# An encoder trunk on one core: new order in three sandwich norms and in the last two attention heads

## The chip, the cores and the metric

One core of a Trainium2 chip runs the whole program in one launch. The metric is device time in microseconds (us). Names of engines as in the profile: PE is TensorE, ACT is ScalarE, DVE is VectorE, POOL is GpSimd, SP is SyncE, which only issues loads and stores here.

## The reference, cut to what matters

Two sequences of 256 tokens (512 rows of 1024 features in fp32) pass two layers. Layer 0 mixes tokens with RWKV-7, layer 1 with grouped-query attention (8 query heads, 2 key heads, 128 features each), and after each mixer comes a gated MLP. Each of the four sub-layers ends and the next begins like this:

```python
x = x + g_m * _rmsnorm(out, ng[1])           # first norm: of the sub-layer's output
h = _rmsnorm(x, ng[2]) * (1 + sc_f) + sh_f   # second norm: of the new x, input of the next sub-layer
f = _conv_ffn(h, ...)
...
p = jax.nn.softmax(s, axis=-1)               # attention, for each head
o = einsum('bhgqk,bkhd->bqhgd', p, v); return o.reshape(Bn, T, D) @ w_o
```

## The kernel before

Every engine has its own instruction queue, written by hand, and the queues meet only in semaphores. A fp32 product is made of three single-pass products: each operand is split into a high part and the rest ("low" part), and high x high, high x low and low x high are summed. For a weight piece (128 x 1024) ACT copies the high part (`high`) and POOL subtracts it to get the low part (`low`); for an activation ACT or POOL makes the high part (`h_hi`, `at_hi`) and DVE the low part (`low_input`).

**The output product of a sub-layer.** The 512 token rows are four tiles g = 0..3 of 128 rows; tile g fills the PSUM banks 2g and 2g+1. Weight pieces p run over the inner dimension (8 pieces for attention, 22 for an MLP). `rows_group` is one tile with one piece: six matmuls of 128 x 512. `rows_opening` does pieces 0 and 1 for one tile (twelve matmuls), and `rows_middle` does the rest, its last three pieces in an order that finishes the tiles one after another (`acc_mm` counts finished tiles). The gates `g_m` come as two rows, one for each sequence, made on PE in PSUM (`gate_row`, signal `row_mm`) and copied out by ACT (`row_into`, signal `row_in`). They are made in banks that tiles 1 and 2 then use, so these tiles' openings wait for `row_in`.

**The norms between two sub-layers**, `norms_between(z, ...)`, for z = 0, 1, 2 (after RWKV, after the first MLP, after attention). For each tile:

- `gated_product` (DVE) multiplies the product's two halves with the gate row into `gated_row`, while ACT's `out_rms` squares and sums the same two halves. The two engines swap halves, so that they never read one bank at once (`out_half`, `sq_sum`). DVE adds the two sums, ACT takes the root.
- `residual` (DVE): a reciprocal and one scalar-tensor-tensor give the new x (`x_new`).
- `in_rms` (ACT) squares and sums the new x and takes the root.
- `unit` (DVE) scales x by the reciprocal of that root (`unit_in`), `turn` (PE) transposes the tile to features x tokens (`turned`).
- `affine_out` (ACT, and DVE for features 4 to 7 of the first sequence) applies scale and shift while copying out of PSUM. Sequence q = 0 needs tiles 0 and 1, sequence q = 1 tiles 2 and 3. Then for each k of eight feature blocks POOL (k even) or ACT (k odd) makes the high part and DVE the low part (`moving`), and PE starts the next product (`piece`), whose block k waits for them, and whose first weight piece waits for `low(w.n, 0)` on POOL.

In these norms ACT's queue takes out_rms(0), in_rms(0), out_rms(1), in_rms(1), out_rms(2), in_rms(2), out_rms(3), the split of the first weight piece, four `affine_out`, in_rms(3), the split of the second piece, the rest. DVE's takes gated_product(g), unit(g-1), residual(g), and unit(3) after its four affine copies. There is one `gated_row`, so tile g's product waits for tile g-1's residual. After the last MLP (z = 3) there are only out_rms, gated_product and residual, and a store of each tile.

**Attention's heads.** `heads(j, ...)` does heads 2j and 2j+1: scores (PE), row maximum (DVE), exponentials with their sums (ACT), scaling of the probabilities (DVE, signal `a_p`), their transposes (PE), a copy out of PSUM (ACT), the product with the values (PE, `weighted`), a copy to `att_out` (DVE). heads(0..2) also project the queries of later heads; in heads(3), the last two (heads 6 and 7), nothing is left to project, and PE waits for the softmax. The splits of the first two blocks of `att_out` (`high_input` on ACT, `low_input` on DVE) and the gate column's preparation on DVE (`row_gains`) stand between heads(2) and heads(3), both gate rows on PE behind head 7's scores, and the openings, in the tile order 3, 1, 2, 0, behind the last `weighted`.

Of the kernel before, what the change touches and what calls it, by code (L numbers as in the profile page):

```python
# [21 lines left out]
ALU = mybir.AluOpType  # L22
# [4 lines left out]
D = 1024  # L27
KT = D // P
NSEQ = 2
SEQ = 256  # L30
TOK = NSEQ * SEQ
# [81 lines left out]
def encoder_trunk(nc, xT, x_rows, cT, params, consts, ada_w, proj_w, lora_a, pair_w, gate_w, sel_w, rw_o, at_kv, at_q,  # L113
# [7 lines left out]
    with ctx:  # L121
# [135 lines left out]
        squares = h_in[:, 0:4, 1, :]  # L257
        gated_row = ffs[:, 0:D]
        unit_rows = (quads(ffs[:, D:2 * D]), h_in[:, 4:8, 1, :])
        stats = pend[:].rearrange("p a n q j -> p (a n q j)")  # L260
# [162 lines left out]
        slot_of = lambda p: p % 3  # L423
        out_count = lambda z, g: 2 * NTILE * z + (2 * g if z < 3 else g) + 2
        in_count = lambda z, g: out_count(z, g) + 1
        square_count = lambda z, g: 3 * NTILE * z + (3 if z < 3 else 2) * g + 1

# [109 lines left out]
        def _(pe):  # L537
# [634 lines left out]
            def heads(j, g, ahead, last_head=False):  # L1172

                for s in range(2):
                    h = 2 * j + s
                    pe.wait_ge(a_q, KVH + 1 + h)
                    pe.wait_ge(a_ex, h + 1)
                    for q in range(NSEQ):
                        for b in range(2):
                            o = q * SEQ + b * P  # L1180
                            last = mm(ps[:, 4 + q, b * SEQ:(b + 1) * SEQ], qh[s][:, o:o + P],
                                      kh[:, g, q * SEQ:(q + 1) * SEQ], start=True, stop=True)
                    last.then_inc(a_sc, 1)
                    if s == 1:
                        weighted(h - 1, 0, g, ahead)
                    if ahead:
                        pe.wait_ge(a_o, h + 1)
                        piece(w.n + h + 2, s, ps[:, s, :], h_hi, h_lo)
                    if last_head and s == 1:
                        gate_row(2, 0)  # L1190
                    pe.wait_ge(a_p, h + 1)
                    pe.wait_ge(a_te, h + 1)
                    for q in range(NSEQ):
                        for k in range(2):
                            for b in range(2):
                                o = (k * 2 + b) * P
                                last = tp(ps[:, 6 + q, o:o + P], prob[:, 2 * q + b, k * P:(k + 1) * P], ident)
                    last.then_inc(a_tr, 1)
                if last_head:
                    gate_row(2, 1)  # L1200
                weighted(h, 1, g, ahead)
# [14 lines left out]
            with pe.Fori(0, 2) as j:  # L1216
                heads(j, 0, True)
            heads(2, 1, True)
            heads(3, 1, False, True)
            w.add(QH, 2)  # L1220
            rows_opening(at_hi, at_lo, KT, 3, mixed_out)
            pe.wait_ge(row_in, 5)
            rows_opening(at_hi, at_lo, KT, 1)
            pe.wait_ge(row_in, 6)
# [11 lines left out]
        def _(act):  # L1236
# [45 lines left out]
            def in_rms(z, g):  # L1282

                act.wait_ge(x_new, NTILE * z + g + 1)
                squared(column(2, g), x_tok[:, g])
                act.wait_ge(sq_sum, square_count(z, g) + 2)
                A(column(3, g), column(2, g), ACT.Sqrt, scale=1.0 / D, bias=ct[:, K_EPS:K_EPS + 1]).then_inc(rms, 1)
# [6 lines left out]
            def norms_between(z, l, shift):  # L1294

                for g in range(2):
                    out_rms(z, g)
                    in_rms(z, g)
                out_rms(z, 2)
                in_rms(z, 2)  # L1300
                out_rms(z, 3)
                high(w.n, 0, w.slot[0], free=w.n)
                act.wait_ge(gains_in, 2 * z + 3)
                act.wait_ge(turned, NTILE * z + 2)
                for k in range(4):
                    affine_out(z, l, shift, k, 0)
                in_rms(z, 3)
                high(w.n + 1, 1, w.slot[1])
                act.wait_ge(turned, NTILE * z + 4)
                for k in range(KT):  # L1310
                    affine_out(z, l, shift, k, 1)
                    if k % 2:
                        act.wait_ge(h_act, 12 * z + 4 + k + 1)
                        if k >= 4:
                            act.wait_ge(h_dve, 4 * z + k - 3)
                        A(seqs(h_hi[:, k, :]), h_in[:, k], ACT.Copy).then_inc(h_high_odd, 1)

            w = Pieces()
# [322 lines left out]

            def heads(j, ahead):
                for s in range(2):
# [3 lines left out]
                    for b in range(4):  # L1647
                        last = A(prob[:, b, :], ps[:, 4 + b // 2, (b % 2) * SEQ:(b % 2 + 1) * SEQ], ACT.Exp,
                                 scale=q_scale[s][:, b:b + 1], bias=stat[:, 4 + b:5 + b], accum_out=stat[:, 8 + b:9 + b])
                    last.then_inc(a_ex, 1)  # L1650
                    if s == 1 and ahead:
                        root_of(KVH + h + 1, 0)
# [14 lines left out]
            heads(2, True)  # L1667
            for k in range(2):
                high_input(a_o, 2 + k + 1, at_hi, att_out, k)
            heads(3, False)  # L1670
            w.add(QH, 2)
            for q in range(NSEQ):
                row_into(2, q)
            fetch_root()
# [10 lines left out]
        def _(dve):  # L1685
# [40 lines left out]
            def gated_product(z, g):  # L1726

                dve.wait_ge(acc_mm, NTILE * z + g + 1)
                dve.wait_ge(row_in, 2 * z + g // 2 + 1)
                if g:  # L1730
                    dve.wait_ge(x_new, NTILE * z + g)
                V.tensor_tensor(gated_row[:, TOK:D], ps[:, 2 * g + 1, :], gate_rows[z][g // 2][:, TOK:D],  # L1732
# [6 lines left out]
            def residual(z, g):  # L1739
# [3 lines left out]
                own.wait()  # L1743
                V.scalar_tensor_tensor(x_tok[:, g], gated_row, column(4, g), x_tok[:, g], ALU.mult, ALU.add).then_inc(x_new, 1)

# [9 lines left out]
            def norms_between(z, l, norm, scale_part, shift):  # L1755
# [5 lines left out]
                for g in range(NTILE):  # L1761
                    gated_product(z, g)
                    if g:
                        unit(z, g - 1)
                    residual(z, g)
                dve.wait_ge(turned, NTILE * z + 2)
                for k in range(4, KT):
                    V.tensor_scalar(h_in[:, k, 0, :].rearrange("p (g t) -> p g t", g=2), turned_in(k, 0), gs[:, k, 0:1],
                                    mod[:, (6 * l + shift) * KT + k, 0:1], ALU.mult, ALU.add).then_inc(h_dve, 1)
                unit(z, NTILE - 1)  # L1770
                for k in range(KT):
# [398 lines left out]

            def heads(j, ahead):
                for s in range(2):
# [16 lines left out]
                    if more:  # L2189
                        scales(1 - s, KVH + h + 1)  # L2190
                for s in range(2):
                    h = 2 * j + s
# [6 lines left out]
            with dve.Fori(0, 2) as j:  # L2199
                heads(j, True)  # L2200
                own.loop_end()
            heads(2, True)
            row_gains(1, 1, 2)
            for k in range(2):
                low_input(att_out[:, k, :], at_lo[:, k, :], at_hi[:, k, :])
            heads(3, False)
            for k in range(2, KT):
# [190 lines left out]
```

## Time and profile before

| | |
|---|---|
| median of three runs | 1819.62 us (1817.23 to 1819.96) |
| the profiled execution | 1818.05 us, its span 1816.2 us |
| busy: PE, DVE, ACT, POOL | 89%, 45%, 40%, 31% of the span |
| the three norms, first tile's product to the next sub-layer's first matmul | from 765.67, 1196.05 and 1409.29 us on |
| heads 6 and 7 until attention's output product | 1352.65 to 1376.24 us |

The profile is one execution. Starts are microseconds from the span's start. A timeline merges equal instructions that follow each other ("x4"), and its duration then holds all of them. DVE, ACT and POOL can have the next instruction's start a little before the end of the one in front, since they overlap by some 0.1 us. An idle time in brackets names what released the engine.

### The profile page before, as it was taken

The numbers are of one execution on the slowest core, as the hardware profiler recorded it, in microseconds if no ns is written. First come the engines' busy times: TensorE is split into PE (matmuls) and PEld (weight loads), VectorE is DVE, ScalarE is ACT, GpSimd is POOL, SyncE is SP. The second block draws the span as 40 slices with busy tenths as digits, with TensorE's granted clock in tenths as the row PEclk, the third lists the DMA queues.
The fourth block names the chain that finished last, engine by engine and source line by source line (L and its number), as shares of the span: only waits on it lengthen the run. The fifth ranks groups of instructions, "written<-read, shape, count | busy, mean of one in ns | idle before, by whom it ended". The sixth has DMA issues, their size and how long they took to land.

```text
span 1816.2 us, 43474 instructions
## 1 busy us (share of the span) xinstructions
PE 1619.4 (89%) x19308; PEld 1285.9 (71%) x19308; DVE 820.7 (45%) x1124; ACT 724.0 (40%) x1168; POOL 564.5 (31%) x290
## 2 busy tenths in 40 slices
PE   5999847888898887979999999978979799999998
PEld 2777436777777776857767888866758688888887
DVE  2755556566677653253333440045542544444102
ACT  3422224444444432353343342254653644444312
POOL 0433032212122110333333444423113244444442
PEclk9999969999999999989999999989989899999999
DMA  7231000111111001445754233212111123223331
GB/s 317 91 126 58 19 11 8 32 33 55 52 56 33 29 29 52 184 159 188 265 193 140 89 97 95 93 47 70 35 58 59 47 92 92 92 92 94 103 93 69
DMA packets 45611, 161.12 MB, mean 89 GB/s; under 512 B 3856, under 2 KB 18448, under 8 KB 42640
## 3 DMA queue, kind: packets, MB, share of 16 engines
q1 hardware_dynamic: 45456, 158.75, 25.8%
q8 instruction: 134, 2.20, 0.5%
q14 instruction: 21, 0.17, 0.0%
HBM read 156.64 MB, written 2.10 MB: 87 GB/s over the span
## 4 chain that ended last, share of the span: by engine, by line
PE 79%; DVE 9%; ACT 5%; issue 3%; POOL 1%; DMA 1%; ACTq 0%; SPq 0%; DVEq 0%; POOLq 0%
PE ps L573 16%; PE ps L559 10%; PE ps L560 10%; PE ps L561 10%; PE ps L892 3%; PE ps L720 3%; PE ps L721 3%; PE ps L722 3%; PE ps L639 2%; PE ps L884 2%; PE ps L870 1%; PE ps L735 1%; PE ps L871 1%; ACT h_pad L1270 1%; DVE area L2045 1%
## 5 line engine op out<-in xcount | busy, mean ns | idle before, releaser
L2246 POOL TENSOR_TENSOR split_w<-raw_w,split_w 128x1024 fp32r<-128x1024 f32 x160 | 386.4, 2416 | 738.0 <-ACT split_w L1331 738.0
L1331 ACT ACTIVATE split_w<-raw_w 128x1024 fp32r<-128x1024 f32 x160 | 169.4, 1059 | 464.6 <-PE ps L561 266.8
L559 PE MATMUL ps<-h_hi,split_w 128*128 128x512 f32 x800 | 323.6, 404 | 9.4 <-DVE h_lo_pad L1708 9.4
L560 PE MATMUL ps<-h_lo_pad,split_w 128*128 128x512 f32 x800 | 321.2, 401 | 0.0
L561 PE MATMUL ps<-h_hi,split_w 128*128 128x512 f32 x800 | 318.3, 398 | 0.0
L559 PEld LDWEIGHTS ps<-h_hi,split_w 128*128 128x128 f32 x800 | 153.1, 191 | 61.7 <-issue 19.8
L573 PE MATMUL ps<-split_w,ff_hi 128*128 128x512 f32 x704 | 188.3, 389 | 0.0
L561 PEld LDWEIGHTS ps<-h_hi,split_w 128*128 128x128 f32 x800 | 151.6, 190 | 36.3
L560 PEld LDWEIGHTS ps<-h_lo_pad,split_w 128*128 128x128 f32 x800 | 151.8, 190 | 34.7 <-issue 0.5
L1783 DVE SCALAR_TENSOR_TENSOR ffs<-ffs,fcur 128x512 f32<-128x512 f32 x44 | 81.0, 1840 | 176.5 <-ACT ffs L1364 176.5
L573 PEld LDWEIGHTS ps<-split_w,ff_hi 128*128 128x128 f32 x704 | 132.0, 188 | 27.4
L1732 DVE TENSOR_TENSOR ffs<-ps,sx 128x512 f32<-128x512 f32 x6 | 4.1, 692 | 241.2 <-PE ps L573 240.8
L573 PE MATMUL ps<-split_w,ff_lo 128*128 128x512 f32 x352 | 108.3, 389 | 0.0
L2266 POOL TENSOR_TENSOR split_p<-o_res,split_p 128x1024 fp32r<-128x1024 f32 x24 | 57.9, 2412 | 128.6 <-ACT split_p L1428 128.6
L720 PE MATMUL ps<-x_split,split_p 128*128 128x512 f32 x192 | 78.0, 406 | 18.5 <-DVE x_split L1849 10.1
L1791 DVE TENSOR_TENSOR ffs<-ffs,ps 128x512 f32<-128x512 f32 x44 | 30.3, 688 | 124.4 <-ACT ffs L1368 124.4
L2282 POOL TENSOR_TENSOR h_pad<-h_pad,area 128x512 f32<-128x512 f32 x16 | 21.3, 1350 | 202.2 <-DVE h_pad L1918 202.2
L721 PE MATMUL ps<-x_split,split_p 128*128 128x512 f32 x192 | 77.5, 403 | 0.0
L722 PE MATMUL ps<-x_split,split_p 128*128 128x512 f32 x192 | 77.1, 402 | 0.0
L573 PEld LDWEIGHTS ps<-split_w,ff_lo 128*128 128x128 f32 x352 | 66.1, 188 | 13.7
L892 PE MATMUL ps<-area 64*64 64x64 f32 x2048 | 69.6, 219 | 6.5 <-issue 6.4
L1849 DVE TENSOR_TENSOR x_split<-area,x_split 128x512 fp32r<-128x512 f32 x24 | 53.0, 2209 | 45.3 <-ACT x_split L1430 45.3
(287 smaller groups left out, 2925.5 us busy)
## 6 DMA issues: line engine op xcount, KB each, us to landing
raw_w<-in_ffn_up SPq DMA_DIRECT2D x88, 512.0 KB, 3.5
raw_w<-in_ffn_down SPq DMA_DIRECT2D x44, 512.0 KB, 3.5
late_b<-in_ada_w SPq DMA_DIRECT2D x7, 2048.0 KB, 8.0
late_a<-in_ada_w SPq DMA_DIRECT2D x7, 2048.0 KB, 9.9
o_res<-in_proj_w SPq DMA_DIRECT2D x24, 512.0 KB, 3.5
area<-in_ada_w SPq DMA_DIRECT2D x12, 1024.0 KB, 6.1
area<-in_ada_w SPq DMA_DIRECT2D x4, 2048.0 KB, 21.6
raw_w<-in_rw_o SPq DMA_DIRECT2D x8, 512.0 KB, 4.2
```

Source lines behind the costliest of these rows:

```text
L559: mm(bank, wh[:, o:o + P], hi[:, k], start=(k == 0), stop=False)
L560: mm(bank, wh[:, o:o + P], lo[:, k], start=False, stop=False)
L561: last = mm(bank, wl[:, o:o + P], hi[:, k], start=False, stop=(k == KT - 1))
L573: last = mm(ps[:, 2 * g + x, :], act_[:, p, g * P:(g + 1) * P], w_[:, x * TOK:(x + 1) * TOK], start=(p == 0 and n == 0), stop=(p == total ...
L720: mm(ps[:, m, :], wh[:, o:o + P], xh, start=(k == 0), stop=False)
L721: mm(ps[:, m, :], wh[:, o:o + P], xl, start=False, stop=False)
L722: last = mm(ps[:, m, :], wl[:, o:o + P], xh, start=False, stop=(k == KT - 1))
L892: last = mm(ps[lo:hi, 2 + n, c * C:(c + 1) * C], xc[lo:hi, n, c, :], mt[lo:hi, n, c, :], start=True, stop=True)
L1331: A(split_w[:, s, 0], raw_w[:, r], ACT.Copy).then_inc(w_hi, 1)
L1783: own(V.scalar_tensor_tensor(seqs(conv[s]), u_pad[s][:, :, 0:SEQ], fcur[:, s, 0:1], seqs(conv[s]), ALU.mult, ALU.add))
L2246: G.tensor_tensor(split_w[:, s, 1], raw_w[:, r], split_w[:, s, 0].bitcast(F32), ALU.subtract).then_inc(w_lo, 1)
L2266: G.tensor_tensor(split_p[:, n % 2, 1], raw_p[:, n % NRAW, :], split_p[:, n % 2, 0].bitcast(F32), ALU.subtract).then_inc(proj_lo, 1)
```

## The change

It has two parts.

**Norms.** On ACT the order becomes out_rms(0), out_rms(1), in_rms(0), out_rms(2), in_rms(1), out_rms(3), in_rms(2), one `affine_out`, in_rms(3), one `affine_out`, the split of the first weight piece, the two other `affine_out`; the split of the second weight piece moves in between the q = 1 blocks k = 3 and k = 4. On DVE residual(g) goes ahead of unit(g-1), and unit(3) goes ahead of the four affine copies. `gated_row` becomes two buffers used in turn (the second lies where `unit_rows[0]` was, which moves to `o_res`), and tile g's product waits for the residual of tile g-2 only. The counts that the waits use are rewritten for the new order.

**Attention.** `row_gains` moves ahead of heads(2). In heads(3) PE makes the first gate row behind head 6's scores instead of behind head 7's, and at head 7, behind `weighted` of head 6, it does the opening of tile 1; the openings behind the last `weighted` are then 3, 2, 0. ACT's copy of the first gate row and its two splits of `att_out` come behind head 6's exponentials, DVE's two low parts behind head 6's probabilities.

```diff
-        gated_row = ffs[:, 0:D]
-        unit_rows = (quads(ffs[:, D:2 * D]), h_in[:, 4:8, 1, :])
+        gated_rows = (ffs[:, 0:D], ffs[:, D:2 * D])
+        unit_rows = (o_res[:, 0:4, SEQ:TOK], h_in[:, 4:8, 1, :])
...
+        unit_count = lambda z, g: 3 * NTILE * z + min(3 * g + 4, 3 * NTILE - 1) + 1
...
# TensorE, heads
-                    if last_head and s == 1:
+                    if last_head and s == 0:
+                        pe.wait_ge(a_rt, KVH + QH)
                         gate_row(2, 0)
+                    elif last_head:
+                        pe.wait_ge(row_in, 5)
+                        rows_opening(at_hi, at_lo, KT, 1, mixed_out)
                     pe.wait_ge(a_p, h + 1)
...
+            w.add(QH, 2)
             heads(3, 1, False, True)
-            w.add(QH, 2)
-            rows_opening(at_hi, at_lo, KT, 3, mixed_out)
-            pe.wait_ge(row_in, 5)
-            rows_opening(at_hi, at_lo, KT, 1)
+            rows_opening(at_hi, at_lo, KT, 3)
             pe.wait_ge(row_in, 6)
             rows_opening(at_hi, at_lo, KT, 2)
...
# ScalarE, norms_between
-                for g in range(2):
+                out_rms(z, 0)
+                for g in range(1, NTILE):
                     out_rms(z, g)
-                    in_rms(z, g)
-                out_rms(z, 2)
-                in_rms(z, 2)
-                out_rms(z, 3)
-                high(w.n, 0, w.slot[0], free=w.n)
+                    in_rms(z, g - 1)
                 act.wait_ge(gains_in, 2 * z + 3)
                 act.wait_ge(turned, NTILE * z + 2)
-                for k in range(4):
+                affine_out(z, l, shift, 0, 0)
+                in_rms(z, 3)
+                affine_out(z, l, shift, 1, 0)
+                high(w.n, 0, w.slot[0], free=w.n)
+                for k in range(2, 4):
                     affine_out(z, l, shift, k, 0)
-                in_rms(z, 3)
-                high(w.n + 1, 1, w.slot[1])
...
+                    if k == 3:
+                        high(w.n + 1, 1, w.slot[1])
...
# ScalarE, heads
+                    if last_head and s == 0:
+                        row_into(2, 0)
+                        for k in range(2):
+                            high_input(a_o, 2 + k + 1, at_hi, att_out, k)
...
-            for k in range(2):
-                high_input(a_o, 2 + k + 1, at_hi, att_out, k)
-            heads(3, False)
+            heads(3, False, True)
             w.add(QH, 2)
-            for q in range(NSEQ):
-                row_into(2, q)
+            row_into(2, 1)
...
# VectorE, norms_between
-                if g:
-                    dve.wait_ge(x_new, NTILE * z + g)
+                if g > 1:
+                    dve.wait_ge(x_new, NTILE * z + g - 1)
+                gated_row = gated_rows[g % 2]
...
                     gated_product(z, g)
+                    residual(z, g)
                     if g:
                         unit(z, g - 1)
-                    residual(z, g)
+                unit(z, NTILE - 1)
                 dve.wait_ge(turned, NTILE * z + 2)
...
-                unit(z, NTILE - 1)
...
# VectorE, heads
+                    if last_head and s == 0:
+                        for k in range(2):
+                            low_input(att_out[:, k, :], at_lo[:, k, :], at_hi[:, k, :])
...
+            row_gains(1, 1, 2)
             heads(2, True)
-            row_gains(1, 1, 2)
-            for k in range(2):
-                low_input(att_out[:, k, :], at_lo[:, k, :], at_hi[:, k, :])
-            heads(3, False)
+            heads(3, False, True)
```

## Rows read from the trace of the kernel before

**Rows 1.** The page, part 4: the chain that ended last, shares by engine

```profile
PE 79%; DVE 9%; ACT 5%; issue 3%; POOL 1%; DMA 1%; ACTq 0%; SPq 0%; DVEq 0%; POOLq 0%
```

**Rows 2.** Timeline of VectorE, third norm: start, duration, engine, line, operation, [idle before <-releaser]

```profile
1409.29 0.69 DVE L1732 TENSOR_TENSOR ffs<-ps,sx 128x512 f32<-128x512 f32 x1 [25.14 <-PE ps L573]
...
1411.46 1.28 DVE L1744 SCALAR_TENSOR_TENSOR x_res<-ffs,pend,x_res 128x1024 f32<-128x1024 f32 x1
...
1414.86 0.69 DVE L1735 TENSOR_TENSOR ffs<-ps,sx 128x512 f32<-128x512 f32 x1 [1.29 <-ACT h_pad L1270]
...
1415.72 0.75 DVE L1753 TENSOR_SCALAR ffs<-x_res,pend 128x1024 f32<-128x1024 f32 x1
...
1416.59 1.29 DVE L1744 SCALAR_TENSOR_TENSOR x_res<-ffs,pend,x_res 128x1024 f32<-128x1024 f32 x1
...
1426.85 1.28 DVE L1744 SCALAR_TENSOR_TENSOR x_res<-ffs,pend,x_res 128x1024 f32<-128x1024 f32 x1
...
1430.57 0.75 DVE L1753 TENSOR_SCALAR h_pad<-x_res,pend 128x1024 f32<-128x1024 f32 x1
1434.65 1.29 DVE L1708 TENSOR_TENSOR h_lo_pad<-h_pad,h_hi 128x512 fp32r<-128x512 f32 x2 [3.33 <-POOL h_hi L2237]
```

**Rows 3.** Timeline of ScalarE, the same norm

```profile
1412.77 1.06 ACT L1270 ACTIVATE h_pad<-x_res 128x1024 f32<-128x1024 f32 x1 [1.55 <-DVE x_res L1744]
...
1414.16 0.58 ACT L1270 ACTIVATE h_pad<-ps 128x512 f32<-128x512 f32 x1
...
1426.12 1.04 ACT L1331 ACTIVATE split_w<-raw_w 128x1024 fp32r<-128x1024 f32 x1
...
1433.38 1.02 ACT L1291 ACTIVATE h_pad<-ps,mod,gs 128x256 f32<-128x256 f32 x2 [2.10 <-PE ps L618]
```

**Rows 4.** Timeline of TensorE, the same norm

```profile
1418.61 1.07 PE L573 MATMUL ps<-split_w,at_hi 128*128 128x512 f32 x4
...
1431.38 1.97 PE L618 MATMUL ps<-ct,h_pad 128*128 128x128 f32 x8 [2.90 <-DVE h_pad L1753]
1435.49 0.77 PE L559 MATMUL ps<-h_hi,split_w 128*128 128x512 f32 x1 [2.15 <-DVE h_lo_pad L1708]
...
1442.83 0.50 PE L559 MATMUL ps<-h_hi,split_w 128*128 128x512 f32 x1 [0.48 <-DVE h_lo_pad L1708]
```

**Rows 5.** Timeline of GpSimd, the same norm

```profile
1438.80 0.63 POOL L2237 CAST h_hi<-h_pad 128x512 fp32r<-128x512 f32 x1 [0.57 <-ACT h_pad L1291]
1439.39 2.83 POOL L2246 TENSOR_TENSOR split_w<-raw_w,split_w 128x1024 fp32r<-128x1024 f32 x1
```

**Rows 6.** The chain that ended last, in order of time: start, duration, what

```profile
1376.59 32.68 PE ps L573 x144
...
1439.89 2.89 DVE h_lo_pad L1708
```

**Rows 7.** Timeline of VectorE, end of the program (z = 3)

```profile
1802.44 0.69 DVE L1732 TENSOR_TENSOR ffs<-ps,sx 128x512 f32<-128x512 f32 x1
...
1804.61 1.28 DVE L1744 SCALAR_TENSOR_TENSOR x_res<-ffs,pend,x_res 128x1024 f32<-128x1024 f32 x1
```

**Rows 8.** Timeline of TensorE, the last two heads

```profile
1352.65 1.97 PE L1181 MATMUL ps<-area 128*128 128x256 f32 x8
...
1363.83 2.83 PE L1181 MATMUL ps<-area 128*128 128x256 f32 x8
...
1371.98 1.10 PE L1197 MATMUL ps<-ct,area 128*128 128x128 f32 x8 [1.81 <-DVE area L2187]
```

**Rows 9.** Busy time in a stretch: us, five engines (x count), granted clock, DMA

```profile
1360.00:1363.00 3.00, 0.93 (x5) 0.94 (x6) 2.23 (x5) 0.11 (x2) 0.00 (x0) 0.50 0.00 0
```

**Rows 10.** Timeline of VectorE, the last two heads

```profile
1355.15 1.29 DVE L1708 TENSOR_TENSOR at_lo<-area,at_hi 128x512 fp32r<-128x512 f32 x2 [2.40 <-ACT at_hi L1336]
1356.36 1.22 DVE L2176 TENSOR_REDUCE area<-ps 128x4 f32<-128x1024 f32 x1
```

**Rows 11.** Timeline of GpSimd, opening of the attention's output product

```profile
1381.69 2.43 POOL L2246 TENSOR_TENSOR split_w<-raw_w,split_w 128x1024 fp32r<-128x1024 f32 x1 [33.04 <-ACT split_w L1331]
```

More of the change, by code:

```diff
@@ L423, in encoder_trunk @@
         slot_of = lambda p: p % 3
-        out_count = lambda z, g: 2 * NTILE * z + (2 * g if z < 3 else g) + 2
-        in_count = lambda z, g: out_count(z, g) + 1
-        square_count = lambda z, g: 3 * NTILE * z + (3 if z < 3 else 2) * g + 1
+        out_count = lambda z, g: 2 * NTILE * z + (max(0, 2 * g - 1) if z < 3 else g) + 2
+        in_count = lambda z, g: 2 * NTILE * z + min(2 * g + 2, 2 * NTILE - 1) + 2
+        square_count = lambda z, g: 3 * NTILE * z + (max(0, 3 * g - 1) if z < 3 else 2 * g) + 1
+        unit_count = lambda z, g: 3 * NTILE * z + min(3 * g + 4, 3 * NTILE - 1) + 1
         def proj_free(eng, n):
@@ L1285, in in_rms @@
                 squared(column(2, g), x_tok[:, g])
-                act.wait_ge(sq_sum, square_count(z, g) + 2)
+                act.wait_ge(sq_sum, unit_count(z, g))
                 A(column(3, g), column(2, g), ACT.Sqrt, scale=1.0 / D, bias=ct[:, K_EPS:K_EPS + 1]).then_inc(rms, 1)
@@ L1640, in _, with heads @@
                 root_of(KVH + s, s)
-            def heads(j, ahead):
+            def heads(j, ahead, last_head=False):
                 for s in range(2):
@@ L1743, in residual @@
                 own.wait()
-                V.scalar_tensor_tensor(x_tok[:, g], gated_row, column(4, g), x_tok[:, g], ALU.mult, ALU.add).then_inc(x_new, 1)
+                V.scalar_tensor_tensor(x_tok[:, g], gated_rows[g % 2], column(4, g), x_tok[:, g], ALU.mult, ALU.add).then_inc(x_new, 1)
             def unit(z, g):
@@ L2169, in _, with heads @@
             scales(0, KVH)
-            def heads(j, ahead):
+            def heads(j, ahead, last_head=False):
                 for s in range(2):
```

## The prediction

> **What bounds the kernel.** I read the page's chain first: 79% of it is TensorE [rows 1], so most of the span is matmuls back to back, which the change does not touch. It can only act where the chain leaves TensorE: in the three norms and in attention's last heads. There I read the four engines' timelines side by side, then the same stretch of the chain in order of time, and for a tile without a second norm the end of the program. The three norms repeat each other: with the first tile's product at 765.67, 1196.05 and 1409.29, their starts agree within 0.1 us up to the first matmul of the next sub-layer, so I work out the third and count it three times.
>
> *A norm now.* Tile 0's product starts at 1409.29, its residual runs 1411.46 to 1412.74. Tile 1's residual starts at 1416.59 and tile 3's at 1426.85 [rows 2]: one tile takes 5.13 us. The reader sees why in tile 1: the product's second half idles 1.29 us for ScalarE [rows 2], which only after x_new is squaring the whole new tile (1412.77) and begins tile 1's half at 1414.16 [rows 3], though TensorE finished that tile near 1412. A loop between two engines, then, and TensorE is done with all four tiles by 1420.2 (the last group starts at 1418.61 [rows 4]; a tile's readers start 1.56 us after its last group does). Behind the loop: x of tile 3 at 1428.13, its unit scaling 1430.57 to 1431.32 [rows 2], transposes 1431.38 to 1433.35 [rows 4], affine copies from 1433.38 [rows 3], first low part 1434.65 [rows 2], TensorE at 1435.49, which stalls again for 0.48 us at 1442.83, for block 6 [rows 4]. In the two other norms that second stall is 1.2 us.
>
> *The last heads now.* Head 6's scores are ready at 1354.62 [rows 8], but their maximum starts at 1356.36, behind two low parts at 1355.15 that waited 2.40 us for ScalarE [rows 10]. Head 7's transposes come at 1371.98 [rows 8], and at 1376.59 TensorE enters 144 matmuls in 32.68 us, 0.227 us each [rows 6]; 48 of them are the four openings.
>
> **The change, part by part.**
>
> *Norm, the tile loop.* Without the second norm in it, a tile takes what it takes at z = 3: product from 1802.44, residual ending at 1804.61 + 1.28 = 1805.89, so 3.45 us [rows 7]. There ScalarE's half is also the last thing to be ready, so I take 3.45 for the new order as it stands. Tile 0 is unchanged (1412.74). Tile 1's product can start at 1412.7, as the second buffer takes away the wait for tile 0's residual, and its residual ends near 1416.1. Then VectorE's unit of tile 0, which needs ScalarE's in_rms(0): 1.39 us (1412.77 to 1414.16 [rows 3]) from 1414.5, ready at 1416.0, in time. The unit and its reciprocal hold VectorE 0.87 us (1415.72 to 1416.59 [rows 2]), so later tiles take 3.45 + 0.8 = 4.25 us: tile 2 ends at 1420.4, tile 3 at 1424.65. Their products start at 1416.9 and 1421.2, after TensorE's tiles (1416.1 and 1420.2), so TensorE is not late. Against 1428.13: **3.5 us**. If each product starts 0.2 us later, as it does in the old order, 2.9 us.
>
> *Norm, the tail.* in_rms(2) is done by 1424.5; one affine copy (0.5 us, 1.02 for two [rows 3]); in_rms(3) from 1424.9 to 1426.3; unit(3) at 1426.6 instead of 1430.57, which gains another 0.4, since the affine copies are now behind it on VectorE. Those copies are covered: blocks 4 to 7 are read last. Tile 2's transposes start near 1425.5 and take 1.97 us at worst [rows 4], so tile 3's run 1427.5 to 1429.4 and the affine copies start **3.9 us** earlier. Now two queues give some back. ScalarE's split of the first piece moves from 1426.12 [rows 3] to about 1426.8; GpSimd's low part behind it (2.43 us without a neighbour [rows 11]) ends at 1430.3, then come four small fills, so the first high part waits for GpSimd until 1430.4, not for ScalarE at 1430.0. TensorE starts about 3.6 us earlier. Then the second piece's split, 1.04 us [rows 3], now stands between blocks 3 and 4, so GpSimd's high part of block 6 comes at 1435.7 instead of 1438.80 [rows 5], 3.1 us earlier. Right behind it GpSimd takes the second piece's low part [rows 5], and VectorE's low part of block 6 then takes 2.89 us [rows 6] where two such take 1.29 [rows 2]: it ends when GpSimd's does. GpSimd's took 2.83 [rows 5]; freed of the neighbour in front it would take 2.43, ending 3.5 us earlier than now. TensorE's matmuls of block 6 wait for this, at any clock that the rows show, so the norm's gain is what block 6 gains: between 3.1 and 3.5, I take **3.3 us, three times 9.9**. Ends: 2.6 (slow products, and GpSimd again held up) and 4.6 (below). Everything behind, pieces and splits, is counted from this first piece, and moves with it.
>
> The Trainium skill (SBUF — State Buffer, "Who interferes with whom") says that GpSimd and a VectorE instruction with two SBUF inputs exclude each other for whole instructions, whoever begins first. The 2.89 us agree, as a full wait; by that rule GpSimd, whose next instruction is already free to start, wins again, which is what the sum assumes.
>
> *Attention, the chain.* The two low parts leave the front of head 6's maximum: it starts at 1354.65, **1.7 us** earlier [rows 10]. What is moved must fit elsewhere. The first gate row falls into TensorE's idle time behind the scores (8 us before head 6's transposes); the gate copy (1 us) and the two high parts (1.1 us) fit between ScalarE's exponentials, ending near 1358.4, and the transposes of head 6, done near 1362; the low parts fit on VectorE before head 7's scores. The row preparation moved ahead of heads(2) costs 0.2 us where VectorE waits for scores anyway: nothing. If these covers failed, the price is up to the 1.7.
>
> *Attention, the opening.* Twelve matmuls, 12 x 0.227 = **2.7 us**, go from behind the last product into the wait for head 7's softmax. Head 7's scores end near 1365.0, head 6's product near 1366.9, the opening at 1369.6; the probabilities come at 1371.98 - 1.7 = 1370.3. It fits with 0.7 us to spare at full clock. But the granted clock is 0.50, 1.2 GHz, just before [rows 9], and head 7's scores took 2.83 us in part at it [rows 8]. The three openings left take 8.2 us; the third piece's split, which ended at 1384.1 [rows 11], comes 1.9 us earlier with the gate row in front of it, 0.7 us before TensorE needs it. Sum 4.4; ends 2.7 (chain gain lost) and 6.2 (clock does not fall, 1.8 more).
>
> **Sum.** 9.9 + 4.4 = 14.3 us. The profiled execution takes 1818.05, so 1803.75; it lies 1.57 below the median of the runs, 1819.62, so the median should be 1819.62 - 14.3 = **1805.3**.
>
> **Rivals.**
> - *The opening runs at half clock.* At 0.50, twelve matmuls take 5.4 us, so the opening ends at 1372.3, past 1371.98, and the chain's 1.7 is lost; the 2.7 stays. For it: the clock row. Against: before, the rise came while head 7's scores ran. 9.9 + 2.7 = 12.6: 1807.0.
> - *VectorE wins the port at block 6.* Then its low part takes 0.65 and TensorE's second stall is gone: the restart's 3.6 plus stalls of 0.5, 1.2 and 1.2, so 13.7 + 4.4 = 18.1: 1801.5. Against: VectorE has to be told of the high part, GpSimd goes straight on.
> - *One part pays nothing.* Norms alone 1809.7, attention alone 1815.2. For the second, something behind block 6 would have to take the norms' gain back; no row shows it.
> - *No change* (within 0.2%, about 3.6 us, which is what a measurement of this kernel can tell apart): this needs both to fail.
> - *Slower.* TensorE's queue is in order, and the opening now stands ahead of head 7's transposes. It waits for the gate copy, two weight splits and two low parts. Were one of these late, say behind head 7's softmax, each microsecond past 1367.6 costs one. They are ready by about 1362, so the margin is over 5 us, and it decides against the change only when one comes after about 1382, 20 us late. No row speaks for that.
>
> **Chances.** Forecast 0.72; half clock 0.10; port 0.07; one part alone 0.05; no change 0.03; slower 0.03. So faster by over 0.2% 0.94, same 0.03, slower 0.03. Range: the ends of the terms give gains of 7.8 + 2.7 = 10.5 (1809.1) and 18.1 (1801.5); the three runs lie up to 2.4 us from their median, which adds about a microsecond at the slow end: 1801.5 to 1810.3.
>
> **What would show it.** In the new profile: residuals in a norm 3.4, 4.3 and 4.3 us apart instead of 5.13; tile 3's unit 3.9 us earlier against the first product; TensorE's first matmul some 22.6 us after the first product instead of 26.2; block 6 still a low part near 2.5 to 2.9 us, with the stall there. In the heads: the maximum right behind head 6's scores, an opening of about 2.7 us ahead of head 7's transposes and ended before the probabilities, three openings behind. The forecast is wrong if GpSimd or ScalarE hold the first split back more than shown, if the opening ends after the probabilities, or if a wait farther on absorbs the shift.

## The result, and the profile after

| | before | changed |
|---|---|---|
| median of 20 runs | 1825.26 us (1817.23 to 1831.97) | 1811.82 us (1807.12 to 1822.80) |
| ratio, 95% interval | | 0.9931 (0.9917 to 0.9946) |
| profiled execution, its span | 1818.05, 1816.2 us | 1811.86, 1809.7 us |

The change takes 0.69%, 12.6 us of the 1825.26 (9.9 to 15.1), and 14.3 were forecast. (The ratio is that of the means of all runs, 1812.16 to 1824.85 us; the medians differ by 13.4 us.) The forecast median, 1805.3 us in a range up to 1810.3, is missed all the same: the three runs of before that it was set against have a median of 1819.62, and twenty have 1825.26. The profiled executions differ by 6.2 us only. The second fact comes from a place where the change is not, and the first may do so too, which runs without a profile can't show. I measure each profile by four marks, the first product of each norm (a VectorE instruction that waits for TensorE) and that of the last MLP, z = 3:

| kernel | first product of norm 1 | to norm 2 | to norm 3 | to z = 3 | sum of the three |
|---|---|---|---|---|---|
| before | 765.67 | 430.38 | 213.24 | 389.57 | 1033.19 |
| before, again (below) | 776.40 | 430.36 | 213.44 | 389.56 | 1033.36 |
| changed | 773.12 | 426.92 | 206.13 | 386.15 | 1019.20 |
| changed, again (below) | 773.50 | 426.96 | 206.17 | 386.16 | 1019.29 |

Behind the first mark the change gives 14.0 us (1033.19 - 1019.20): 3.5, 7.1 and 3.4. Ahead of it, where no instruction was touched, this execution took 7.45 us longer.

**The third norm after.** VectorE's timeline of the changed kernel (the first tile's product, three residuals, the unit of tile 3, low parts; compare [rows 2]):

```profile
1406.17 0.69 DVE L1738 TENSOR_TENSOR ffs<-ps,sx 128x512 f32<-128x512 f32 x1 [22.54 <-PE ps L574]
...
1411.69 1.28 DVE L1750 SCALAR_TENSOR_TENSOR x_res<-ffs,pend,x_res 128x1024 f32<-128x1024 f32 x1
...
1415.91 1.28 DVE L1750 SCALAR_TENSOR_TENSOR x_res<-ffs,pend,x_res 128x1024 f32<-128x1024 f32 x1
...
1420.13 1.28 DVE L1750 SCALAR_TENSOR_TENSOR x_res<-ffs,pend,x_res 128x1024 f32<-128x1024 f32 x1
...
1423.32 0.75 DVE L1759 TENSOR_SCALAR h_pad<-x_res,pend 128x1024 f32<-128x1024 f32 x1
...
1427.63 1.29 DVE L1713 TENSOR_TENSOR h_lo_pad<-h_pad,h_hi 128x512 fp32r<-128x512 f32 x2 [1.75 <-POOL h_hi L2244]
...
1433.37 3.46 DVE L1713 TENSOR_TENSOR h_lo_pad<-h_pad,h_hi 128x512 fp32r<-128x512 f32 x2 [0.51 <-POOL h_hi L2244]
```

The residuals end at 1412.97, 1417.19 and 1421.41, so they are 4.2 us apart where they were 5.13; tile 3's is done 15.24 us behind the first product instead of 18.84, and the unit of tile 3 starts 17.15 instead of 21.28 behind it. ScalarE (one half of tile 2, the split of the first weight piece, that of the second; compare [rows 3]):

```profile
1414.47 0.60 ACT L1273 ACTIVATE h_pad<-ps 128x512 f32<-128x512 f32 x1 [0.82 <-DVE ffs L1738]
...
1423.44 1.04 ACT L1335 ACTIVATE split_w<-raw_w 128x1024 fp32r<-128x1024 f32 x1
...
1429.30 1.04 ACT L1335 ACTIVATE split_w<-raw_w 128x1024 fp32r<-128x1024 f32 x1
```

It now waits for VectorE by 0.82 us in tile 2, where VectorE waited 1.29 us for it in each of tiles 1 to 3. TensorE (transposes of tile 3, first matmul of the next sub-layer, block 6; [rows 4]) and GpSimd (low part of the first piece, high part of block 6, low part of the second piece; [rows 5]):

```profile
1424.13 1.97 PE L619 MATMUL ps<-ct,h_pad 128*128 128x128 f32 x8
1428.47 0.77 PE L560 MATMUL ps<-h_hi,split_w 128*128 128x512 f32 x1 [2.37 <-DVE h_lo_pad L1713]
...
1436.28 0.50 PE L560 MATMUL ps<-h_hi,split_w 128*128 128x512 f32 x1 [0.57 <-DVE h_lo_pad L1713]
```

```profile
1424.56 2.35 POOL L2253 TENSOR_TENSOR split_w<-raw_w,split_w 128x1024 fp32r<-128x1024 f32 x1 [20.24 <-ACT split_w L1335]
...
1432.49 0.85 POOL L2244 CAST h_hi<-h_pad 128x512 fp32r<-128x512 f32 x1 [0.95 <-ACT h_pad L1294]
1433.31 2.38 POOL L2253 TENSOR_TENSOR split_w<-raw_w,split_w 128x1024 fp32r<-128x1024 f32 x1
```

The first matmul comes 22.30 us behind the first product instead of 26.20, block 6's 30.11 instead of 33.54. That is the norm's gain, 3.43 us; of the 3.90 at the first matmul 0.47 is lost on the way to block 6, whose stall stays. GpSimd's low part starts at 1433.31, VectorE's of block 6 at 1433.37, and this row of the chain (with the run of matmuls that attention's openings begin; [rows 6]) shows what that costs VectorE:

```profile
1376.17 29.98 PE ps L574 x132
...
1433.37 2.87 DVE h_lo_pad L1713
```

**The last heads after.** VectorE's maximum of head 6, and TensorE (scores of head 6, transposes of head 6, scores of head 7, beginning and end of the moved opening, transposes of head 7; [rows 8, 10]):

```profile
1355.16 1.22 DVE L2182 TENSOR_REDUCE area<-ps 128x4 f32<-128x1024 f32 x1 [2.26 <-PE ps L1182]
```

```profile
1353.08 1.97 PE L1182 MATMUL ps<-area 128*128 128x256 f32 x8
...
1360.86 1.97 PE L1202 MATMUL ps<-ct,area 128*128 128x128 f32 x8 [4.02 <-DVE area L2193]
1362.62 3.62 PE L1182 MATMUL ps<-area 128*128 128x256 f32 x8
...
1367.76 1.27 PE L574 MATMUL ps<-split_w,at_hi 128*128 128x512 f32 x4
...
1370.24 0.61 PE L574 MATMUL ps<-split_w,at_lo 128*128 128x512 f32 x2
1371.56 1.09 PE L1202 MATMUL ps<-ct,area 128*128 128x128 f32 x8 [0.71 <-DVE area L2193]
```

The maximum stands right behind the scores. The opening begins with no idle time in front and ends at 1370.85, and head 7's transposes wait another 0.71 us for the probabilities, as forecast. 132 matmuls follow instead of 144. But from the end of head 6's scores to head 7's transposes it takes 16.51 us, and 17.36 before: the chain gave 0.85 us, not 1.7, since head 7's scores took 3.62 us where they had taken 2.83 [rows 8].

### The profile page after: what moved, and what is told of

It is laid out like the page before. It is cut to its first block, busy times and chain, and to the rows that moved or that the text cites. A ratio compares the mean times of both kernels' runs of the same rounds, so it can differ in the third digit from the quotient of the medians.

```text
span 1809.7 us, 43474 instructions
## 1 busy us (share of the span) xinstructions
PE 1625.3 (90%) x19308; PEld 1290.8 (71%) x19308; DVE 820.6 (45%) x1124; ACT 725.2 (40%) x1168; POOL 560.1 (31%) x290
## 4 chain that ended last, share of the span: by engine, by line
PE 81%; DVE 9%; ACT 4%; issue 4%; POOL 1%; DMA 1%; ACTq 0%; SPq 0%; DVEq 0%; POOLq 0%
PE ps L574 16%; PE ps L560 10%; PE ps L561 10%; PE ps L562 10%; PE ps L893 3%; PE ps L721 3%; PE ps L722 3%; PE ps L723 3%; PE ps L640 2%; PE ps L885 1%; PE ps L871 1%; PE ps L736 1%; PE ps L872 1%; DVE area L2051 1%; PE ps L1182 1%
## 5 line engine op out<-in xcount | busy, mean ns | idle before, releaser
L2289 POOL TENSOR_TENSOR h_pad<-h_pad,area 128x512 f32<-128x512 f32 x16 | 22.3, 1413 | 207.2 <-DVE h_pad L1924 207.2
L574 PEld LDWEIGHTS ps<-split_w,ff_lo 128*128 128x128 f32 x352 | 66.1, 188 | 13.7
```

The lines of the kernel that those rows point to most:

```text
L574: last = mm(ps[:, 2 * g + x, :], act_[:, p, g * P:(g + 1) * P], w_[:, x * TOK:(x + 1) * TOK], start=(p == 0 and n == 0), stop=(p == total ...
```

## The experiments

Each is compared by the four marks with the changed kernel, where nothing else is said.

**1. Norms only**, attention's hunks taken back.

> Only the norms' part of the change; attention as before. Read by the distances between the first products of the norms (first to second, second to third, third to the last MLP's), which were 430.38, 213.24 and 389.57 us before and 426.92, 206.13 and 386.15 with the whole change. Theory (each norm gives 3.4 us, the front part of the program varies by itself): 426.9, 209.8, 386.2, 10.3 us in all, a ratio near 0.9943, and a first product of the first norm anywhere between 764 and 775 us. Rival (the new norms also cost something ahead of them, as the changed kernel's first product came 7.45 us later): the same distances, the first product at 773 again, a ratio near 0.998.

Measured: first mark at 769.24, then 426.96, 209.91, 386.16; ratio 0.9947 (0.9925 to 0.9968). The three norms give 3.42, 3.33 and 3.41 us against before, whatever the first mark does.

**2. Attention only**, the norms' hunks taken back.

> Only the attention's part of the change; norms as before. Theory: distances 430.4, 209.6 and 389.6 us, so 3.7 us in all (2.7 from the opening that is moved, 0.9 from the chain), a ratio near 0.998. Rival (the chain's part needs the norms' earlier start): 2.7 us, a second distance of 210.5.

Measured: 770.01, then 430.36, 209.72, 389.61; ratio 0.9972 (0.9953 to 0.9991). 3.52 us by itself, so the parts add up: 10.16 + 3.52 = 13.7, and the whole has 14.0.

**3. The second piece's split behind block 7.**

```diff
-                    if k == 3:
+                    if k == KT - 1:
                         high(w.n + 1, 1, w.slot[1])
```

> The changed kernel, with ScalarE's split of the second weight piece behind block 7 instead of behind block 3, so that GpSimd's low part of that piece comes after VectorE's low parts of blocks 6 and 7. Theory (TensorE's second stall of 1.81, 1.84 and 0.57 us in the three norms is VectorE's low part of block 6 held up by GpSimd): the stall goes, the first matmul of the piece stays 22.2 to 22.3 us after the first product, and the distances fall by 1.8, 1.8 and 0.6 us, 4 us in all. Rival (the second piece's low part then comes too late and TensorE waits for it instead): the same distances or longer ones, with a wait in front of the second piece.

Measured: 424.88, 204.92, 385.26; ratio to before 0.9905 (0.9880 to 0.9930). The stall at block 6 is gone in all norms, the first matmul unmoved (22.32, 22.18, 22.31). The gains are 2.0, 1.2 and 0.9 us, 4.1 in all as forecast, but the second norm's is smaller: there the rival holds in part, as TensorE's row at the second piece shows.

```profile
1219.43 0.50 PE L560 MATMUL ps<-h_hi,split_w 128*128 128x512 f32 x1 [0.82 <-POOL split_w L2253]
```

**4. GpSimd lets block 6 go first.** The split stays behind block 3.

```diff
+                pool.wait_ge(moving, (KT, 2 * KT, 4 * KT)[z] + KT - 1)
                 low(w.n + 1, 1)
```

> The changed kernel, with one wait more: GpSimd begins the low part of the second weight piece only when VectorE's low part of block 6 is done. Theory (the two exclude each other, whoever begins first): block 6's low part takes 0.65 us instead of 2.87, GpSimd's ends about 0.7 us later, and the distances fall by the stalls, 1.8, 1.8 and 0.6 us. Rival (block 6's low part is slow for another reason): it takes 2.9 us again, and the distances stay or grow.

Measured: 424.95, 204.67, 385.45; ratio to before 0.9902 (0.9876 to 0.9928). Nothing but the order of these two instructions differs, and 4.1 us go. VectorE's last two low parts and GpSimd's behind them, third norm:

```profile
1419.53 1.29 DVE L1713 TENSOR_TENSOR h_lo_pad<-h_pad,h_hi 128x512 fp32r<-128x512 f32 x2 [0.51 <-POOL h_hi L2244]
```

```profile
1420.31 2.77 POOL L2254 TENSOR_TENSOR split_w<-raw_w,split_w 128x1024 fp32r<-128x1024 f32 x1 [0.81 <-DVE h_lo_pad L1713]
```

Both low parts take 1.29 us, where they took 3.46. So block 6's 2.87 us was the neighbour's time. That GpSimd's took 2.77 here, with block 7's low part in front, and 2.38 in the changed kernel with nothing in front, is the same wait the other way round. The Trainium skill's rule that the one that begins first holds the other up for the whole instruction (SBUF — State Buffer, "Who interferes with whom") agrees with both.

**5. The opening back behind the last product**, the rest of attention's part as changed.

```diff
-                    elif last_head:
-                        pe.wait_ge(row_in, 5)
-                        rows_opening(at_hi, at_lo, KT, 1, mixed_out)
...
-            rows_opening(at_hi, at_lo, KT, 3)
+            rows_opening(at_hi, at_lo, KT, 3, mixed_out)
+            pe.wait_ge(row_in, 5)
+            rows_opening(at_hi, at_lo, KT, 1)
```

> The changed kernel with the opening of tile 1 back behind the last product (order 3, 1, 2, 0); all else as changed. Theory (attention's gain is 2.7 us from the opening and only the rest, about 0.9, from the chain): the second distance grows from 206.13 to 208.85 us. Rival (the opening in front of head 7's transposes takes away part of the chain's gain): it grows by less than 2 us, and head 7's transposes come more than 0.7 us earlier against head 6's scores.

Measured: the second distance 208.78, so the opening is worth 2.65 us; the others 426.78 and 386.15. From head 6's scores to head 7's transposes it takes 16.51 us here too: the opening took nothing from the chain.

**6. Idle products in the last heads.**

```diff
                         gate_row(2, 0)
+                        pe.wait_ge(a_o, QH - 1)
+                        for _ in range(12):
+                            mm(ps[:, 0, 0:P], ones, ident, start=True, stop=True)
```

> The changed kernel with 12 idle products (128x128, about 0.24 us each at full clock, into a bank that nobody reads) on TensorE behind the first gate row, in the wait for head 6's probabilities. Theory (the chain's gain was 0.9 instead of 1.7 us since the granted clock fell in that wait and rose only behind head 7's scores): the clock stays at 1.00, head 6's transposes take 1.1 instead of 1.97 us, head 7's scores 1.8 instead of 3.62, and the second distance falls from 206.13 by 2 to 3 us. Rival (the clock is not what these matmuls wait for, or the idle products delay the transposes): no change or up to 1 us longer.

Measured: the second distance 202.30, 3.8 us less; the others 426.95 and 385.87; ratio to before 0.9910 (0.9887 to 0.9934). TensorE's rows: head 6's scores, the idle products (each shows as two matmuls), head 6's transposes, head 7's scores and transposes:

```profile
1343.53 3.44 PE L1182 MATMUL ps<-area 128*128 128x256 f32 x8
...
1348.59 2.84 PE L1195 MATMUL ps<-ct 128*128 128x128 f32 x24
1352.77 1.09 PE L1205 MATMUL ps<-ct,area 128*128 128x128 f32 x8 [1.34 <-DVE area L2196]
1353.70 1.89 PE L1182 MATMUL ps<-area 128*128 128x256 f32 x8
...
1360.91 1.09 PE L1205 MATMUL ps<-ct,area 128*128 128x128 f32 x8 [0.85 <-DVE area L2196]
```

Head 6's transposes take 1.09 us instead of 1.97, head 7's scores 1.89 instead of 3.62. TensorE's row of these two together (stretch, us, busy, granted clock, DMA share, GB/s), in the changed kernel and here:

```profile
1360.86:1366.24 5.38, 5.38 (x17) 0.50 0.00 0
```

```profile
1352.77:1355.59 2.82, 2.82 (x17) 1.00 0.00 0
```

From the end of head 6's scores to head 7's transposes it takes 13.94 us instead of 16.51. So the clock was what the chain had lost to, and these 2.57 us are more than the 0.85 that I missed. The other 1.26 of the 3.8 us lie ahead of the idle products, where nothing was edited. Head 4's scores, in the changed kernel and here, show where the clock fell in one execution and not in the other:

```profile
1324.94 3.76 PE L1182 MATMUL ps<-area 128*128 128x256 f32 x8
```

```profile
1316.96 1.97 PE L1182 MATMUL ps<-area 128*128 128x256 f32 x8
```

In runs 8 and 9, which have the same idle products, they took 3.54 and 3.76 us, so these 1.26 us are luck.

**7. One buffer for the gated row again.**

```diff
-                if g > 1:
-                    dve.wait_ge(x_new, NTILE * z + g - 1)
-                gated_row = gated_rows[g % 2]
+                if g:
+                    dve.wait_ge(x_new, NTILE * z + g)
+                gated_row = gated_rows[0]
...
```

> The changed kernel with a single buffer for the gated row again, each tile's product behind the residual of the tile in front. Theory (the loop's gain is the order of ScalarE's and VectorE's work, the second buffer gives some 0.2 us for tile 1 and little for the others, whose unit scaling lies between): first matmul of the next sub-layer at 22.4 to 22.6 us instead of 22.2 to 22.3, distances longer by 0 to 0.3 us. Rival (the second buffer is what breaks the loop): distances longer by 1 us or more.

Measured: first matmul at 22.52, 22.39 and 22.52 us, distances 427.03, 206.11, 386.40. The second buffer is worth 0.2 us up to the first matmul and 0 to 0.25 in the end; the order of the work is the gain.

**8. Idle products in the norms too**, with runs 3 and 6 in one kernel. `filler(bank, count, finished, n)` waits for a signal and then does `count` idle products.

```diff
+                    if g == 2:
+                        filler(5, 12, out_half, 2 * (base + 3))
                     pe.wait_ge(unit_in, base + g + 1)
...
+                filler(0, 9, h_act, 3 * base + 4)
                 done[0] += 1
```

> The changed kernel with the second piece's split behind block 7, the 12 idle products in the last heads, and in each norm 12 idle products between the transposes of tiles 1 and 2 and 9 behind those of tile 3. Theory (after the stall of block 6 is gone, the first piece is slow since the granted clock is 0.50 until some 6 us after its start): the clock stays at 1.00 in the norms, the first piece runs at the pace of its blocks, and each distance falls by 1 to 3 us more than without the idle products (424.9, 204.9, 385.3), the second by 2 to 3 more for the heads. Rival (the blocks come no faster than at half clock, or the idle products delay the transposes): distances within 0.5 us of these, but for the heads' part.

Measured: 425.94, 201.85, 385.18; ratio to before 0.9922 (0.9893 to 0.9951). The clock was 1.00 all through, the first piece ran faster, and it did not pay: in the first norm the distance is 1.1 us longer than in run 3, and against run 9 (below), which is this kernel without idle products in the norms, the three are 0.4 us longer, 0.2 shorter and 0.2 longer. VectorE's low parts, GpSimd's of the second piece and TensorE's stall, first norm:

```profile
790.73 8.28 DVE L1725 TENSOR_TENSOR h_lo_pad<-h_pad,h_hi 128x512 fp32r<-128x512 f32 x8 [1.76 <-POOL h_hi L2256]
```

```profile
795.82 2.64 POOL L2265 TENSOR_TENSOR split_w<-raw_w,split_w 128x1024 fp32r<-128x1024 f32 x1 [1.33 <-ACT split_w L1347]
```

```profile
799.07 0.50 PE L560 MATMUL ps<-h_hi,split_w 128*128 128x512 f32 x1 [1.61 <-DVE h_lo_pad L1725]
```

Eight low parts that take some 0.7 us each where nothing holds them up last 8.28: the last one, block 7's, fell behind GpSimd's start at 795.82, and TensorE waited 1.61 us for it. The stall that run 3 had removed had come back one block later.

**9. Runs 3 and 6 together**, no idle products in the norms.

> The changed kernel with the second piece's split behind block 7 and the 12 idle products in the last heads; no idle products in the norms. Theory (the two are independent, and in the run with idle products in the norms the second piece's low part on GpSimd held up block 7 instead of block 6, which cost 1 us in the first norm): distances 424.9, 201.1 and 385.3 us, 15.5 us below the changed kernel's 819.2 to 811.3 minus nothing else, that is 7.9 us less than the changed kernel in all. Rival (the parts overlap): the second distance stays above 202.

(The sums in it are slips: the three distances of the changed kernel make 1019.2 us, the three expected 1011.3, which is the 7.9 less that it names.) Measured: 425.55, 202.07, 384.96, sum 1012.6, 6.6 us less; ratio to before 0.9886 (0.9857 to 0.9914). The rival's bound of 202 is just passed, but the two parts do not overlap. From the end of head 6's scores to head 7's transposes it takes 13.94 us, as in run 6, and from norm 2's first product to the end of those scores 153.54, where run 3 has 153.81. The 201.1 had counted run 6's 1.26 us of luck as the idle products' gain. The first distance is 0.67 us longer than in run 3, with no edit between them there: the first piece began at a granted clock of 0.50 here (794 to 796 us; its first matmul took 0.77 us) and of 0.91 there (786 to 788 us; 0.47 us).

**10. VectorE takes the second piece's low part**, with runs 3 and 6 and idle products in the norms (12 and 6).

```diff
-                low(w.n + 1, 1)
+                pool.wait_ge(w_lo, w.n + 2)
...
+                dve.wait_ge(w_hi, second + 2)
+                V.tensor_tensor(split_w[:, 1, 1], raw_w[:, 1], split_w[:, 1, 0].bitcast(F32),
+                                ALU.subtract).then_inc(w_lo, 1)
```

> As the run before, with idle products in the norms (12 between the transposes of tiles 1 and 2, 6 behind tile 3) and the second piece's low part moved from GpSimd to VectorE, behind block 7's low part (128x1024, two operands in SBUF: 1.23 us in the heads, against GpSimd's 2.4). Theory (with the clock at 1.00 the first piece runs at the pace of its blocks, and the only thing that kept this from paying was GpSimd's low part, first as block 7's neighbour, then as the second piece's wait of 0.82 us): no wait over 0.3 us behind the first matmul but for blocks, the second piece starts near 28.7 us after the first product instead of 29.6 to 30.7, distances 423.8, 199.7 and 383.3. Rival (the blocks themselves are now the pace, from ScalarE's and GpSimd's high parts): distances within 0.5 us of the run before.

Measured: 424.07, 199.56, 383.41, sum 1007.04, 26.2 us below before and 12.2 below the changed kernel; ratio to before 0.9860 (0.9835 to 0.9884). VectorE in the third norm, and TensorE's busy time and granted clock (us, busy, clock, DMA share, GB/s) beside it:

```profile
1419.85 6.11 DVE L1725 TENSOR_TENSOR h_lo_pad<-h_pad,h_hi 128x512 fp32r<-128x512 f32 x8 [1.75 <-POOL h_hi L2260]
1425.88 1.22 DVE L1793 TENSOR_TENSOR split_w<-raw_w,split_w 128x1024 fp32r<-128x1024 f32 x1
```

```profile
1421.00:1426.00 5.00, 4.94 (x20) 1.00 0.19 75
```

Eight low parts in 6.11 us, the second piece's in 1.22, no stall but that of the first block, and the second piece starts at 28.73 and 28.78 us in the second and third norm. This is the fastest version here, 5.5 us less than run 9; about 0.6 of that lies between the second norm and the end of head 6's scores, where the two do not differ. VectorE's low part without idle products in the norms was not run, so the two edits are not told apart.

**11 and 12. Before and changed once more.**

> The kernel before once more, for a second profile. Theory (the front part, ahead of the first norm, varies from execution to execution through pairs of heads that run partly at a granted clock of 0.50, and the rest hardly varies): distances 430.4, 213.2 and 389.6 us within 0.5, the first product anywhere between 762 and 775 us, later by the pairs that show a mean clock below 1.00. Rival (the front part of the kernel before is steady, and it is the edits that lengthen it): the first product at 765.7 within 1 us.

> The changed kernel once more, for a second profile. Theory: distances 426.9, 206.1 and 386.2 us within 0.5, the first product anywhere between 762 and 775 us. Rival: the first product at 773 again within 1 us.

Measured: in the first table. The distances repeat within 0.2 us. The kernel before has its first product 10.73 us later than in its first profile, against the rival and 1.4 us past the expected range; the changed kernel has it 0.38 later, which theory and rival both allow. VectorE's row for it:

```profile
776.40 0.69 DVE L1732 TENSOR_TENSOR ffs<-ps,area 128x512 f32<-128x512 f32 x1 [24.98 <-PE ps L573]
```

## Why the prediction was right or wrong

**The step that failed is the last one, from the gain to the time.** I took the profiled execution and the median of three runs as the level of the kernel before, and added about a microsecond to the range for their scatter; the level was off by 5.6 us. The part ahead of the first norm took 762.7 to 776.4 us in the 14 profiles, with the same instructions in all; the spread of 13.7 us is nearly that of the whole runs (14.7 us before, 15.7 changed). The profile of before lay near the low end of it. From the median of twenty runs, the same sum would have given 1825.26 - 14.3 = 1811.0; 1811.82 was measured. Why the three were low stays open. They are the first, third and fourth from below of the twenty; the other seventeen have a mean 13.7 us above the changed kernel's. In three later sets the kernel before had medians of 1821.38, 1823.28 and 1827.43 us (11, 23 and 11 runs), so the level may also differ from set to set.

A part of the spread can be seen in two pairs of heads of the RWKV scan that follow each other, as TensorE's busy time and granted clock (columns as above), in the changed kernel:

```profile
410.11:470.55 60.44, 52.13 (x1738) 0.92 0.14 42
470.55:526.83 56.28, 50.16 (x1776) 1.00 0.16 47
```

and in the second profile of before:

```profile
528.93:584.51 55.58, 48.99 (x1752) 1.00 0.15 46
584.51:647.00 62.49, 52.32 (x1735) 0.92 0.13 40
```

The pairs at 1.00 (2.4 GHz) take 56.28 and 55.58 us, those in which the clock falls to 0.50 (1.2 GHz) for a while, from 414 to 424 us in the first of these rows, 60.44 and 62.49. TensorE was sparsely busy ahead of both falls (0.98 of 2 us at 412 to 414, 0.87 at 586 to 588), but as sparsely without a fall too (1.02 of 2 at 466 to 468). Which pairs it hits differs from execution to execution. The clock is not the whole of it: over the profiles, pairs at 1.00 take 54.3 us (run 6) to 59.6 (changed, again), and in the 14 profiles the first product's time and the time at 0.50 between 240 us and it (some 44 to 72 us, by the granted clock in steps of 2 us) have a correlation of 0.64 only. That the clock costs time agrees with run 6, where holding it up in another place gave 2.57 us back; in the scan itself it was not tried. What decides when it falls, and what else moves the scan, stays open.

**The sum** came out close, 14.3 against 14.0 us by the marks, partly since two misses cancel: the norms gave 10.2 us (run 1) where 9.9 were forecast, attention 3.5 (run 2) where 4.4 were. That the ratio's 12.6 us is also the half-clock rival's sum is chance. The range's fast end adds attention's 4.4 us, not the 6.2 that its own term allows; the time fell at the other end.

**The norms**: 3.3 us each forecast, 3.43 measured at block 6 (3.46 and 3.42 by the marks of norms 1 and 3). Tile period 4.25 forecast, 4.2 measured; first matmul at 22.6, measured 22.3. The first high part's wait for GpSimd, the second split between blocks 3 and 4, and block 6 behind GpSimd came as worked out. Runs 3 and 4 show that the last was the end of the chain. In the first two norms the stall there grew from 1.17 and 1.27 us to 1.81 and 1.84. The rival in which VectorE wins did not happen; in run 4, where it was made to, it was worth 4.1 us, near the 3.8 that it was priced at (18.1 - 14.3).

**Attention**: 2.7 forecast for the opening, 2.65 measured (run 5), 1.7 for the chain, 0.85 measured. This term was mis-sized: I carried head 7's scores over with the 2.83 us of before, but they ran earlier and so for longer at a granted clock of 0.50. The half-clock rival named the opening; the opening ran at full clock and the scores in front of it did not. Run 6 shows the cause.

**The slower rival** did not happen: what the opening waits for was there, and it began at 1367.76 without idle time.

## What to carry to other kernels

Forecast a difference, and set it against a level only after seeing how far that level varies between executions: marks inside the program, at the first instruction that the edit can move, showed 14.0 us, within 0.2 us in a second pair of profiles, where whole runs had a spread of 15. Even a stretch between marks can hold luck: in runs 6 and 9 the clock moved one by 1.3 and 0.7 us where no edit was. When a loop between two engines is unwound, the end of the chain moves to whatever stands next in a queue; here two instructions in the other order were worth another 4 us. A duration taken from a stretch at changing clock belongs to that stretch: earlier work may run at the lower clock for longer.

## What the runs showed that I had not expected

- Twelve idle products in a wait of 4 us gave 2.6 us back (run 6), more than the whole chain term of the forecast.
- VectorE made the second piece's low part (128x1024, two operands in SBUF) in 1.22 us, GpSimd in 2.4: the split that the kernel gives GpSimd is twice as fast on the engine whose work it held up.
- Faster matmuls alone gave nothing in the norms (run 8 against run 9): the low part that TensorE waits for moved from block 6 to block 7 and fell behind the same GpSimd instruction.
